# A decoder block on eight cores: forgetting attention in four groups of two heads laid into its projections, and later loads asked for one stage ahead

## What was changed

FoX becomes four groups of two heads with panels 256 wide. K, V and Q of a group have two sets of buffers; the attention steps of group g-1 are dealt out between the projection products of group g (the first six products of group 1 stand alone, and the last group's attention runs with no projection beside it). The window of x is streamed four times, not twice; V's products are 256 wide, so there are twice as many. The projections have two PSUM banks (6 and 7) and the attention one pair of accumulators (4 and 5) where it had two. From group 1 on ScalarE does all evictions of projections. The exponential and the mask of an own-block step come one step later. The forget logits of a tile are evicted at once.

Loads: at the start, tile 0 of x and the first K panel come in quarters in turn. WG16, WGK and the first two x tiles of the prefix stage are asked for after the last Q projection. The first two panels of the linear attention are asked for in the prefix stage, the x of token chunks has three buffers and not four. The merge has two sets of panels, the first asked for during the linear attention, with no barrier between them, and its first products are dealt out between the last turns; 11 of the 16 chunks of w_out are loaded during the merge.

```diff
-    w_fox = din("w_fox", [2, 3, 128, DC * 512])
+    w_fox = din("w_fox", [4, 3, 128, DC * 256])
...
-    KT = sb([128, 4, NWIN], BF16, at=OFF_OGT)
-    VA = sb([128, NBLK, 4, 130], BF16)
-    QT = sb([128, 4, NOWN], BF16)
+    KT = [sb([128, 2, NWIN], BF16, at=OFF_OGT + 16392 * k) for k in range(2)]
+    VA = [sb([128, NBLK, 2, 130], BF16, at=OFF_LOCAL if k == 0 else None) for k in range(2)]
+    QT = [sb([128, 2, NOWN], BF16) for _ in range(2)]
...
-    WPF = [sb([128, DC, 512], BF16) for _ in range(3)]
+    t8 = sb([128, 32], F32)
+    OFF_WF = top[0]
+    WF = [[sb([128, DC, 256], BF16) for _ in range(3)] for _ in range(2)]
...
-    XK = [sb([128, NPRE, 256], BF16) for _ in range(2)]
-    OFF_WGK = top[0]
-    WGK = sb([128, DC, 1024], BF16)
-    OFF_TEMP = top[0]
+    XK = [sb([128, NPRE, 256], BF16)]
...
-    WP3 = [sb([128, 3072], BF16, at=OFF_W if k == 0 else None) for k in range(4)]
...
+    WM = []
+    for a in (OFF_PANELS + 16384, OFF_PANELS):
+        WM.append([sb([128, DC if k < 3 else 8, 128], BF16, at=a + 4096 * k) for k in range(4)])
...
+    wo_at = [OFF_WO + 4096 * k for k in range(9)] + [OFF_TAIL + 4096 * k for k in range(2)]
+    N_BESIDE = len(wo_at)
...
+    WO = [sb([128, DC * 128], BF16, at=a) for a in wo_at]
...
+    def fox_groups(g):
         for ti, (t0, n) in enumerate(FOX_TILES):
-            x_used[hp, ti] = ("q", hp, ti, 3) if t0 >= OWN0 else ("v" if hp else "ff", hp, ti, len(tile_blks(t0, n)) - 1)
+            nb = len(tile_blks(t0, n))
+            yield from (("k", ti, h) for h in range(2))
+            yield from (("v", ti, tb) for tb in range(nb))
+            if g == 0:
+                yield "ff", ti, 0
+            if t0 >= OWN0:
+                yield from (("q", ti, h) for h in range(2))
...
+    def fox_order(g):
+        todo = list(fox_groups(g)) if g < 4 else []
+        n_steps = n_it + 2 if g else 0
+        alone = 6 if g == 1 else 0
+        done = 0
+        for j, p in enumerate(todo):
+            yield ("proj", *p)
+            if g == 1 and j == 0:
+                yield ("cum",)
+            upto = max(0, j + 1 - alone) * n_steps // (len(todo) - alone)
+            for kk in range(done, upto):
+                yield ("att", kk)
+            done = upto
+        for kk in range(done, n_steps):
+            yield ("att", kk)
+    def fox_by(g, what, ti, k):
+        return "act" if g or k % 2 == 0 else "dve"
...
-        ring = Ring([0, 1, 2, 3, 4])
-        acc = Ring([5, 6])
+        ring = Ring([6, 7])
...
+        def merge_product(k, dch, ai):
+            a, n = tiles3[ai]
+            w, src, kc = WM[dch % 2][k], (XT, XT, OGT, OFT)[k], 8 if k == 3 else DC
+            if ai == 0:
+                pe.wait_ge(*F.on("wm_in%d%d" % (dch % 2, k), dch))
+            if k == 2 and (dch, ai) == (0, 0):
+                pe.wait_ge(*F.on("gla_dve", "og", 3, NQ - 1, 3))
+            project(("m%d" % k, dch, ai), ("out_m%d" % k, dch, ai), 128, n, lambda dc: w[:, dc, :], lambda dc: src[:, dc, a:a + n], kc)
+        for ai in range(3):
+            for k in range(2):
+                merge_product(k, 0, ai)
+                for tb in range((ai * 2 + k) * 2, min(NQ, (ai * 2 + k) * 2 + 2)):
...
+                    merge_product(k, dch, ai)
...
+    def pe_fox(pe, project, ring):
+        slots = Ring([0, 1])
+        for g in range(5):
+            for what, *args in fox_order(g):
+                if what == "proj":
+                    pe_fox_project(pe, project, ring, g, *args)
+                elif what == "cum":
+                    pe.wait_ge(*F.on("lf", 8))
+                    for k, m in enumerate((tri, ones)):
+                        pe.matmul(ps[k][:, 0:NBLK * 8], lhsT=m, rhs=LF.rearrange("p b h -> p (b h)"), start=True, stop=True).then_inc(
+                            *F.up("grp", "cum", k))
+                else:
+                    pe_fox_attend(pe, slots, g - 1, args[0])
...
+    def pe_fox_project(pe, project, ring, g, what, ti, k):
+        t0, n = FOX_TILES[ti]
+        X, (wk, wv, wq) = XTF[ti % 2], WF[g % 2]
+        def x_ready(dc):
+            if dc % 4 == 0:
+                pe.wait_ge(*F.on("x_in%d%d" % (ti % 2, dc // 4), g, ti))
+                if g == 0 and ti == 0:
+                    pe.wait_ge(*F.on("wk0_in%d" % (dc // 4)))
+        if g and (what, ti, k) == ("k", 0, 0):
+            pe.wait_ge(*F.on("wk_in%d" % (g % 2), g))
+        if (what, ti, k) == ("v", 0, 0):
+            pe.wait_ge(*F.on("wv_in%d" % (g % 2), g))
+        if (what, ti, k) == ("q", 6, 0):
+            pe.wait_ge(*F.on("wq_in%d" % (g % 2), g))
+        if (what, ti, k) == ("ff", 0, 0):
+            pe.wait_ge(*F.on("wff_in"))
+        key, frees = (what, g, ti, k), ("out_%s_%s" % (what, fox_by(g, what, ti, k)), g, ti, k)
+        if what == "k":
+            project(key, frees, 128, n, lambda dc: wk[:, dc, k * 128:k * 128 + 128], lambda dc: X[:, dc, 0:n], DC,
+                    x_ready if k == 0 else lambda dc: None)
...
+            project(key, frees, rows, 256, lambda dc: X[:, dc, r0:r0 + rows], lambda dc: wv[:, dc, :], DC)
...
+            for i, b in enumerate(tile_blks(t0, n)):
+                r0, rows = blk(b)[0] - t0, blk(b)[1]
+                for dc in range(DC):
+                    m = pe.matmul(ps[bank][0:rows, i * 8:i * 8 + 8], lhsT=X[:, dc, r0:r0 + rows], rhs=WFF[:, dc, :], start=(dc == 0), stop=(dc == DC - 1))
+            m.then_inc(*F.up("grp", *key))
+            ring.freed_by(bank, "out_ff", ti)
...
+    def pe_fox_attend(pe, slots, g, kk):
+        K, V, Q = KT[g % 2], VA[g % 2], QT[g % 2]
+        if kk == 0:
+            for what, k in (("k", 0), ("k", 1), ("v", 1), ("v", 2), ("q", 0), ("q", 1)):
+                pe.wait_ge(*F.on("out_%s_%s" % (what, fox_by(g, what, 8, k)), g, 8, k))
+            if g == 0:
+                pe.wait_ge(*F.on("out_cum", 0))
+        if kk < n_it:
+            kind, h, t, b = items[kk]
+            if kind == "pre":
+                slot, busy = slots.take()
+                bank_of["s", g, kk] = slot
+                if busy:
+                    pe.wait_ge(*F.on(*busy))
+                for k in range(2):
+                    m = pe.matmul(pairs[slot][:, k, 0:342], lhsT=K[:, h, (b + k) * 128:(b + k + 1) * 128],
+                                  rhs=Q[:, h, t * 342:t * 342 + 342], start=True, stop=True)
+                m.then_inc(*F.up("grp", "s", g, kk))
+                slots.freed_by(slot, "att_act", "pre", g, kk)
...
+                    if j != b + 1:
+                        slot, busy = slots.take()
+                        if busy:
+                            pe.wait_ge(*F.on(*busy))
+                    bank_of["so", g, kk, j] = slot, int(j == b + 1)
...
+            acc = ps[4 + (kind == "own")]
+            first, last = it == first_it[kind, h, t], it == last_it[kind, h, t]
+            if it == first_it["pre", h, t] and (g, h, t) != (0, 0, 0):
+                n1 = g * 6 + h * 3 + t - 1
+                pe.wait_ge(*F.on("att_dve", "mixed", n1 // 6, n1 % 6))
...
+    def act_fox_attend(act, g, kk):
...
+        if 1 <= kk <= n_it and items[kk - 1][0] == "own":
+            it = kk - 1
...
+            act.activation(out=PO[nth[it] % 2][0:QB, 0:n], in_=TMP[nth[it] % 2][0:QB, 0:n], func=AF.Exp, scale=1.0, bias=C0[0:QB]).then_inc(
+                *F.up("att_act", "own", g, it))
+        if kk < n_it and items[kk][0] == "pre":
+            act.wait_ge(*F.on("grp", "s", g, kk))
...
+            act.activation(out=PP[nth[kk] % 3], in_=pairs[bank_of["s", g, kk]][:, :, 0:342], func=AF.Exp, scale=SCL, bias=C0).then_inc(
+                *F.up("att_act", "pre", g, kk))
...
-        pool.dma_start(out=WFF, in_=panel(w_ff, DC)).then_inc(*F.up("wff_in", by=16))
-        for hp in range(2):
-            for k, name in enumerate(("wk_in", "wv_in", "wq_in")):
-                if hp:
-                    pool.wait_ge(*F.on("grp", *(("k", 0, 8, 3), ("v", 0, 8, 2), ("q", 0, 8, 3))[k]))
-                pool.dma_start(out=WPF[k], in_=panel(w_fox[hp, k], DC)).then_inc(*F.up(name, hp, by=16))
+        for g in range(4):
             for ti, (t0, n) in enumerate(FOX_TILES):
                 if ti >= 2:
-                    pool.wait_ge(*F.on("grp", *x_used[hp, ti - 2]))
-                elif hp:
-                    pool.wait_ge(*F.on("grp", *x_used[0, 7 if ti else 8]))
...
-                for g in range(4):
-                    pool.dma_start(out=XTF[ti % 2][:, 4 * g:4 * g + 4, 0:n], in_=xT_v[:, 4 * g:4 * g + 4, t0:t0 + n]).then_inc(
-                        *F.up("x_in%d%d" % (ti % 2, g), hp, ti, by=16))
+                    pool.wait_ge(*F.on("grp", *x_last[g, ti - 2]))
+                elif g:
+                    pool.wait_ge(*F.on("grp", *x_last[g - 1, 7 if ti else 8]))
+                for q in range(4):
+                    pool.dma_start(out=XTF[ti % 2][:, 4 * q:4 * q + 4, 0:n], in_=xT_v[:, 4 * q:4 * q + 4, t0:t0 + n]).then_inc(
+                        *F.up("x_in%d%d" % (ti % 2, q), g, ti, by=16))
```

(130 more changed lines are left out.)

496 lines of the change are left out of this document (187 added, 309 removed).

## The computation

```python
D_MODEL = 2048; BATCH = 2; SEQ = 4096; FOX_HEADS = 8; FOX_DH = 128; D_FF = 5632

def fox_attention(q, k, v, log_f):
    c = jnp.cumsum(log_f, axis=1).transpose(0, 2, 1)
    ...
        s = (jnp.einsum('bhqd,bhkd->bhqk', q_i, kh)
             + c_i[..., :, None] - c[..., None, :])
        s = jnp.where(pos_k[None, :] <= pos_q[:, None], s, -jnp.inf)
        pr = jax.nn.softmax(s, axis=-1)
        return jnp.einsum('bhqk,bhkd->bhqd', pr, vh)
...
def token_mixers(x, w_in, ..., w_branch_gla, w_branch_fox, w_out):
    proj = x @ w_in
    gq, gk, gv, gr, glr, fq, fk, fv, ff, ma, mb = jnp.split(proj, offsets, axis=-1)
    ...                                   # o: gated linear attention of gq, gk, gv, glr
    y_gla = o @ w_branch_gla
    log_f = jax.nn.log_sigmoid((ff + b_forget).astype(f32))
    of = fox_attention(fqh, fkh, fvh, log_f).reshape(B, S, FOX_W).astype(x.dtype)
    y_fox = of @ w_branch_fox
    merged = jax.nn.sigmoid(ma) * y_gla + jax.nn.sigmoid(mb) * y_fox
    return merged @ w_out

    # in reference():
    x = layer_norm(ALPHA * x + mix, ln1_g[i], ln1_b[i])
    ffn = conv_gated_mlp(x, w_gate[i], w_up[i], conv_w[i], conv_b[i], w_down[i])
    x = layer_norm(ALPHA * x + ffn, ln2_g[i], ln2_b[i])
    x = x + jax.nn.sigmoid(x @ w_ple_gate[i]) * (p[i] @ w_ple_proj[i])
```

## Where the time went without the edit

| what | value |
|---|---|
| median of three runs | 3630.48 us (3624.84 to 3634.48) |
| profiled execution, its own time | 3627.85 us |
| span in the profile, slowest core | 3626.8 us (cores: 3607.8 to 3626.8) |
| granted TensorE clock, mean of a core | 0.962 to 0.964 |
| PE busy | 3253.3 us, 90% of the span |
| PE weight loads, VectorE, ScalarE busy | 1910.3, 1169.7, 931.7 us |
| waits of PE, longest in total | on xT loads 62.0 us; on VectorE (L1117) 49.2 us; on w_out 25.7 us; on w_gkk 22.2 us |
| data moved by the core's DMA queues | 242.98 MB, mean 67 GB/s |

### Its profile

The page is one execution under the profiler, slowest core; times in us unless marked ns, Lnnn a source line. Parts: engine busy times, 40 slices in busy tenths (PEclk is TensorE's granted clock), DMA queues, the critical chain, the costliest instruction groups (busy, mean ns, idle before and its releaser), DMA issues.

```text
span 3626.8 us, 53472 instructions; the slowest of 8 cores (3607.8 to 3626.8 us)
## 1 busy us (share of the span) xinstructions
PE 3253.3 (90%) x20178; PEld 1910.3 (53%) x20332; DVE 1169.7 (32%) x2198; ACT 931.7 (26%) x1435; POOL 251.7 (7%) x414
## 2 busy tenths in 40 slices
PE   3998889988759999999998999886999999999959
PEld 1455664456624444776775666543555445554424
DVE  0112331123325501344432111147444214444463
ACT  0111770017724401334431111124111001111143
POOL 1001000100000000000000000122000000000000
PEclk9998989999979999999998999998999999999979
DMA  8546203510063473233213434462444444445424
GB/s 125 70 55 98 35 1 47 72 22 2 1 98 66 70 122 65 47 59 59 48 24 62 82 62 81 70 128 57 77 77 77 80 72 76 76 76 94 75 54 115
DMA packets 94968, 242.98 MB, mean 67 GB/s; under 512 B 8944, under 2 KB 52336, under 8 KB 89600
## 3 DMA queue, kind: packets, MB, share of 16 engines
q0 software_dynamic: 81328, 222.02, 37.7%
q1 hardware_dynamic: 13392, 17.54, 1.7%
HBM read 453.14 MB, written 8.39 MB: 127 GB/s over the span
## 4 chain that ended last, share of the span: by engine, by line
PE 78%; DMA 7%; DVE 5%; ACT 5%; issue 4%; POOL 0%; DVEq 0%; SPq 0%; ACTq 0%; another core or an unknown queue 0%; POOLq 0%
PE psum L389 63%; PE psum L753 5%; PE psum L729 5%; ACT arena L812 4%; DMA arena<-w_mb 2%; DMA arena<-xT 1%; DMA arena<-w_out 1%; DVE arena L1437 1%; PE psum L459 1%; DMA arena<-w_gkk 1%; PE psum L488 1%; DVE arena L1117 1%; PE psum L470 1%; PE psum L498 1%; DMA arena<-w_branch_gla 1%
## 5 line engine op out<-in xcount | busy, mean ns | idle before, releaser
L389 PE MATMUL psum<-arena 128*128 128x342 bf16 (+5 forms) x14955 | 2498.0, 326 | 202.7 <-DMA arena<-xT 62.0
L389 PEld LDWEIGHTS psum<-arena 128*128 128x128 bf16 (+1 forms) x15072 | 1456.0, 101 | 1229.8 <-issue 240.0
L812 ACT ACTIVATE arena<-psum,arena 128x684 bf16<-128x684 f32 x288 | 226.7, 827 | 31.0 <-PE psum L459 28.4
L729 PE MATMUL psum<-arena 128*128 128x512 bf16 x747 | 172.8, 382 | 24.4 <-DMA arena<-w_gkk 22.2
L753 PE MATMUL psum<-arena 128*128 128x512 bf16 x752 | 167.6, 383 | 1.8 <-DVE arena L1400 0.8
L459 PE MATMUL psum<-arena 128*128 128x342 bf16 x576 | 141.1, 329 | 22.1 <-ACT arena L812 9.3
L488 PE MATMUL psum<-arena 128*114 128x130 bf16 x1728 | 152.6, 227 | 4.3 <-DVE arena L1416 3.6
L488 PEld LDWEIGHTS psum<-arena 128*114 128x114 bf16 x1728 | 142.1, 136 | 26.4 <-issue 7.7
L903 ACT COPY arena<-psum 128x342 f32<-128x342 f32 x66 | 29.4, 446 | 432.9 <-PE psum L389 432.9
L729 PEld LDWEIGHTS psum<-arena 128*128 128x128 bf16 x768 | 71.7, 98 | 113.9 <-issue 35.7
L1232 DVE TENSOR_TENSOR arena<-psum,arena 128x342 f32<-128x342 f32 x48 | 24.7, 515 | 322.6 <-PE psum L389 322.6
(11 more groups left out here) (173 smaller groups left out, 2173.6 us busy)
## 6 DMA issues: line engine op xcount, KB each, us to landing
arena<-xT POOLq DMA_DIRECT2D x48, 512.0 KB, 15.7
arena<-w_gate POOLq DMA_DIRECT2D x44, 512.0 KB, 5.1
arena<-w_up POOLq DMA_DIRECT2D x44, 512.0 KB, 5.1
arena<-w_down POOLq DMA_DIRECT2D x32, 704.0 KB, 6.8
arena<-w_fox POOLq DMA_DIRECT2D x6, 2048.0 KB, 17.3
arena<-xr POOLq DMA_DIRECT2D x24, 512.0 KB, 11.9
arena<-xtok POOLq DMA_DIRECT2D x8, 1536.0 KB, 21.3
arena<-xT POOLq DMA_DIRECT2D x24, 342.0 KB, 9.7
```

The lines of the kernel that those rows point to most:

```text
L389: m = pe.matmul(ps[bank][0:out_cols, 0:free], lhsT=w(dc), rhs=act(dc), start=(dc == 0), stop=(dc == kc - 1))
L729: m = pe.matmul(ps[bank], lhsT=WGK[:, dc, c * 128:c * 128 + 128], rhs=X[:, dc, :], start=(dc == 0), stop=(dc == DC - 1))
L812: act.activation(out=PP[nth[kk] % 3], in_=pairs[bank_of["s", hp, kk]][:, :, 0:342], func=AF.Exp, scale=SCL, bias=C0).then_inc(*F.up("att_a ...
```

## Expected

TensorE was taken to bound the kernel, with the change filling its gaps. Terms 77 + 20 + 45 + 33 + 18 + 12 - 20 - 39 - 7 = 139 us, less 9, gave 3630 - 130 = 3500 us, range 3455 to 3555.

## Measured

Change in run time: -4.4%.

The changed kernel took 3472.53 us (median) beside 3631.02 us: a ratio of 0.9562, 95% interval [0.9541, 0.9583], 158 us less. Forecast were 3500 us in a range of 3455 to 3555. The profiled execution took 3469.34 us. In some runs of any of these kernels the cores of one die show a lower granted clock and take longer (here one of four, 3645.92 us): the ratios and the experiments' times leave such runs out, the median of 3472.53 us has it in.

What follows compares the result with a forecast made beforehand.

Steps and rivals of the forecast that it cites:

- Dealing the attention in between products: FoX: three of four groups' attention run inside projections, about 217 us of dense work in place of 294, giving back 77 us.
- the 10 us for it: FoX, last group's attention: alone on one pair of accumulators, it takes some 10 us longer.
- the 77 us: FoX attention: work dense and at full clock is about 290 us; dealing three groups into projections gives back 77 us.
- The start: Group 0: first product waits until 64 us, 50 us of it behind 6 MB of weights; quarters should save 20 us.
- The boundaries: Three group boundaries: tile 0 of x waits for tile 8; quarters land in 15.7 us; 13 us each, 39 us lost.
- Narrow V products: V projections in FoX: weight loads double, costing some 7 us more.
- The wait on w_gkk: Wait on the w_gkk load: its 40 us and its slow clock go, saving 45 us.
- w_out: Wait on the w_out load: its 48 us mostly go, saving 33 us.
- The linear attention's end: Entry of the merge, credited to the linear attention in the stage table: 12 us saved.
- The merge: Merge stage: its gaps, 14 us in 250, give 18 us.
- The 9 us set aside for evictions on ScalarE behind the exponentials: ScalarE: 9 us taken off the gain for in-order coupling of evictions with the exponentials.
- The rival to the forecast: x streamed twice more: at 80 GB/s a core, passes take 250 us, not 200; ends near 3650 us; slower 0.05.

## Looking back

### Why the kernel became faster, and where the forecast was off

The main cause, measured: TensorE sets the kernel's time, and two changes closed gaps in its work: on the slowest core its idle time fell from 373 to 260 us, and the time with a matmul in flight from 3253 to 3207 us. With the attention put back in one block ahead of each group's projections, and all else kept, the kernel took about 80 us more (ratio to the kernel before 0.9783 in place of 0.9562). With only the early loads of the prefix stage, the merge and w_out undone it took about 105 us more (0.9852, with a wide interval, 0.9785 to 0.9918; 95 us between the same core's spans). The whole change gained 158 us, 3631.02 to 3472.53. The two parts make 185 us, 27 more than that. If they add, what is left of the change (groups of two heads with x streamed twice more, the new start, the earlier first loads of the linear attention) cost about 27 us net; that was not run.

Step by step:

- Direction and cause (TensorE bounds the kernel, the change fills its gaps): right. The forecast was 130 us, 158 were measured.
- Dealing the attention in between products was forecast to bring 50 us net (77, less 20 for the single pair of accumulators and less 7 for narrow V products). The mechanism was right, the size was off: 405 us of attention before, 99 for the last group and 222 for the other three after, so 84 us. Three things were mis-sized. The time of attention before was 405 us and not 392, as the 7 us of vector work ahead of each pass was left out (13 us). The last group's attention, alone on one pair of accumulators, took 99 us, and 98 us is what two heads had taken before: the 10 us for it were not paid (9 us). And the three groups that are dealt in cost 74 us each, 222 in all, where 217 plus 17 for mixing and narrow V were forecast (12 us).
- The reason given for the 77 us: the attention's work, dense and at full clock, is 290 us, and what it takes above that, standing alone, is gaps and slow clock. The 290 holds: at full clock TensorE was busy for 72 us with the attention of two heads, 288 for all, and a dealt-in attention cost 74 us. The slow clock as a part of the loss does not hold: in the kernel with attention in blocks it took 98 us at a granted clock of 1.00, as long as at 0.90 before and 99 us at 0.92 in the changed kernel. Of the 98 us TensorE was idle for 26, and 24 of them were waits on ScalarE and VectorE: by these waits, what the attention alone loses is the turn from TensorE to another engine and back, which products of the projection cover when they stand between the steps. No run changed the length of that turn itself.
- Dealing in also pays for loads, which the forecast saw only as a risk. With the attention in blocks, the bare projections of a group, 128 us of products, took 148 us in groups 1 and 2, with 17.7 us of waits on x, and 132 us in group 3, with 2.6 us, the one group with no 3 MB of next panels in the queue ahead of x. So it was these panels more than the second streaming of x that the bare products could not cover. In that form FoX took until 1033 and 1049 us on two cores, where the kernel before took until 1042 and 1045: groups of two heads with no dealing in gain next to nothing, though w_gkk's 40 us are gone. Mixed with attention the same loads have 198 us, at a DMA share of 0.56, and behind its boundary no product of a dealt-in group waits on x.
- The start was forecast to save 20 us and saved none on the slowest core of the changed kernel: group 0 ended at 218 us with the issue of the next load, just when 64 us of waiting and 154 us of products would have (its last product ended at 215 us there, at 205 to 216 us across the cores). The products start earlier, but then go at the speed of the loads (126 to 129 GB/s at a DMA share of 0.91 to 0.93 in the first 100 us), and the 3 MB of the next group's panels stand in the queue ahead of tiles 5 to 8 of x. With these panels moved behind the last tile, group 0 ended at 197 and 190 us in two traces, in place of 215 on the same core. Two runs took 3454 and 3457 us, some 16 us less; a third, with two cores at a lower clock, took 3483 us, so there is no interval. The forecast had counted the bytes ahead of the first product, not all those of the group. The stretches with x in rows of 1 KB moved 126 to 129 GB/s at the start and 154 to 168 at the boundaries. Between 2220 and 2242 us, where chunks of w_out in rows of 4 KB and shorter rows of x were moved together, it was 209 GB/s; no run separates the size of the rows from the rest. The Trainium skill, DMA: Bandwidth & Descriptors, section "Where 436 GB/s comes from", puts the HBM limit of a core at about 358 GB/s. No stretch named here came near it.
- The boundaries (tile 0 of the next pass can be asked for only when tile 8 is used up) were forecast to cost 39 us; they cost 47.5: on the slowest core the last quarter of the tile landed 15 to 17 us after the issue each time (11.5 to 12 us on another core), and the product that goes with it ran at the lower level of 1.2 GHz after the idle time (granted clock 0.53 to 0.58 in the stretch; its 16 matmuls took 7.5 us, not 3.5). By the Trainium skill, TensorE: Matmul & The Clock Gate, section "What's actually happening", idleness takes the clock to 1.2 GHz and activity releases it to 2.4; these stretches agree. The half clock was left out of the term. And the 15.7 us that the forecast took for four quarters is the median time from issue to landing of a single one of 512 KB; that the four together came to about as much is luck. With sixteen attention steps held back for each of two boundaries the distance from group to group fell by 5.4 and 5.5 us of 202 and 215, so the gap is real and can be filled; new waits on x, behind the next panels, took a part of it back.
- Narrow V products were forecast to cost 7 us, as their weight loads double. They cost nothing that shows: a tile's 32 K products (512 wide, at 10.74 us for 49 before, 0.219 us each) and 64 V products (256 wide) took 13.91 us, which leaves 0.108 us for a V product, half of 0.219.
- The wait on w_gkk: 45 forecast, 40 measured. w_out: 33 forecast, 38 measured, from 194 us for the stage to 156. The linear attention's end: 12 and 12.
- The merge was under-sized: 18 forecast, 37 measured (430 us to 393). The forecast took 18 us from 14 us of gaps in a stretch of 250 us, which by itself makes 24 for the stage. The whole stage had 30 us idle, 11 of them in its first 89 us, at a granted clock of 0.93; after the change 3 us are left. The other 10 us are busy time, 400 us before and 390 after.
- The 9 us set aside for evictions on ScalarE behind the exponentials were not needed: no wait of a projection product on such an eviction is among the waits of the dealt-in groups.
- The rival to the forecast, that twice more passes over x at 80 GB/s a core eat the gain, did not come: while attention is dealt in, groups 1 and 2 moved 85 to 88 GB/s, at a DMA share of 0.56 to 0.58, with no pause for loads, and the boundaries show that 154 to 168 GB/s can be moved. (The 3650 us given for it do not follow from its own numbers: four passes of 250 us in place of 200 are 200 us more than 3500, so 3700.)

FoX's total, 76 us by the terms and 76 us measured, was right because its errors cancelled: 34 us too little for the dealing in, 20 too much for the start, 8.5 too little cost for the boundaries, 5 too much for w_gkk. Two cores set side by side make it a little luckier still: on core 3 alone FoX gained 72 us, on core 2 alone 96.

Open: no run tried what the 15 us of idle time that a dealt-in group still has are worth. How much of the 105 us belongs to which of the three early loads is read from the stages, not from a run for each.

### What to carry to other kernels

A stage that waits at every step for another engine costs far less when independent products are dealt in between its steps, and its gain is to be read from its length alone less its busy time at full clock (98 less 72 us here, where 24 were gained). Splitting work into smaller groups multiplies the streamed input, so compare the load of one tile with the products of one tile, and find the group that has nothing to hide it (the first one here). Count every byte that stands in the queue ahead of a tile, and ask for a later group's panels behind the tiles that are needed first.

### What was not expected of the hardware

An attention block of two heads took 98 us at a granted clock of 1.00 and 99 us at 0.92, and half a block of four took 98 us at about 0.90: in a block whose engine waits at each step, the clock made next to no difference. And 256-wide products with a weight load ran at 0.108 us each, no slower for a column than 512-wide ones at 0.219 us.
